# Ten unread 264-column products a layer placed in TensorE's waits, from the end of sample attention to the first chunk

**Profiler page.** One profiled execution on the slowest core, in us unless ns is written; L12 is line 12 of the kernel. 1 busy time (PEld: TensorE's weight loads), 2 busy tenths in 40 slices (PEclk: granted clock), 3 DMA queues, 4 the chain that ended last, 5 costly groups with the idle time before them and its releaser, 6 DMA issues.

```text
span 1689.2 us, 39730 instructions
## 1 busy us (share of the span) xinstructions
PE 1634.2 (97%) x14978; PEld 1487.5 (88%) x14978; DVE 1157.4 (69%) x2227; ACT 370.4 (22%) x966; POOL 110.8 (7%) x156
## 2 busy tenths in 40 slices
PE   7999999989999999999999999999799999999997
PEld 7999988668887889999999999876688878899997
DVE  7887746778581348887788876667876621688877
ACT  3221013542101312220022200144320033122200
POOL 0000000224000000000000000002420010000000
PEclk9999999999999999999999999999999999999999
DMA  7543832861277454452544546348404683444443
GB/s 270 191 165 143 280 122 104 260 210 32 105 251 274 153 197 150 163 204 96 210 177 168 217 140 229 129 126 264 159 4 170 232 302 125 175 175 159 158 145 112
DMA packets 70151, 293.40 MB, mean 174 GB/s; under 512 B 8577, under 2 KB 35394, under 8 KB 41714
## 3 DMA queue, kind: packets, MB, share of 16 engines
q1 hardware_dynamic: 60386, 235.33, 39.9%
q0 software_dynamic: 9616, 56.16, 9.1%
HBM read 282.86 MB, written 8.59 MB: 173 GB/s over the span
## 4 chain that ended last, share of the span: by engine, by line
PE 89%; DVE 7%; issue 1%; ACT 1%; DVEq 0%; POOL 0%; ACTq 0%; POOLq 0%
PE bank L676 48%; PE bank L423 37%; DVE arena L1772 3%; PE bank L1075 2%; PE bank L426 1%; PE bank L858 1%; ACT arena L1469 1%; DVE sq L1772 0%; DVE small L1772 0%; DVE arena L1787 0%; DVE rstd L1816 0%; DVE ring_a L1772 0%; DVE sq L1790 0%; PE bank L1064 0%; DVE arena L1784 0%
## 5 line engine op out<-in xcount | busy, mean ns | idle before, releaser
L676 PE MATMUL bank<-arena 128*128 128x132 f32 x3104 | 392.6, 276 | 0.0
L676 PEld LDWEIGHTS bank<-arena 128*128 128x128 f32 x3104 | 369.8, 190 | 0.8 <-ACT sq L1493 0.7
L1772 DVE TENSOR_TENSOR arena<-arena 128x512 f32<-128x512 f32 (+6 forms) x467 | 247.5, 530 | 58.1 <-ACT arena L1498 39.9
L1493 ACT ACTIVATE sq<-bank 128x132 f32<-128x132 f32 (+1 forms) x352 | 107.3, 308 | 441.9 <-PE bank L676 439.6
L423 PE MATMUL bank<-arena 64*64 64x64 f32 (+5 forms) x3568 | 182.6, 265 | 10.0 <-DVE arena L1772 3.4
L676 PE MATMUL bank<-hT,arena 128*128 128x132 f32 x1344 | 179.1, 276 | 3.3 <-ACT sq L1493 3.2
L423 PEld LDWEIGHTS bank<-arena 64*64 64x64 f32 (+3 forms) x3568 | 144.6, 133 | 42.4 <-issue 26.9
L423 PE MATMUL bank<-arena,ring_c 128*128 128x264 f32 (+1 forms) x768 | 174.3, 385 | 1.4 <-ACT arena L1469 1.4
L423 PEld LDWEIGHTS bank<-arena,ring_c 128*128 128x128 f32 x768 | 144.8, 190 | 29.1 <-issue 5.8
L676 PEld LDWEIGHTS bank<-hT,arena 128*128 128x128 f32 x1344 | 164.2, 190 | 4.0 <-ACT sq L1493 2.2
L676 PE MATMUL bank<-arena,ring_b 128*128 128x132 f32 x1408 | 166.9, 276 | 0.0
(11 more groups left out here) (174 smaller groups left out, 1624.2 us busy)
## 6 DMA issues: line engine op xcount, KB each, us to landing
ring_c<-in_blocks SPq DMA_DIRECT2D x56, 1024.0 KB, 4.9
ring_a<-in_ffn_gu SPq DMA_DIRECT2D x46, 1024.0 KB, 4.8
arena<-in_ffn_gu SPq DMA_DIRECT2D x40, 1024.0 KB, 4.8
ring_b<-in_ffn_down SPq DMA_DIRECT2D x32, 1024.0 KB, 5.0
arena<-in_pages SPq DMA_DIRECT2D x112, 144.0 KB, 3.5
ring_b<-in_ffn_down SPq DMA_DIRECT2D x16, 768.0 KB, 4.9
arena<-in_mem_k POOLq DMA_DIRECT2D x8, 1024.0 KB, 7.9
arena<-in_mem_v POOLq DMA_DIRECT2D x8, 1024.0 KB, 5.9
```

Of the source, the lines that this page charges most:

```text
L676: last = nc.tensor.matmul(out, tile_of(weights, k), rhs, start=start and k == 0, stop=stop and k == len(operands) - 1, skip_group_check=True)
L1493: signal(f"copied{k}").by(nc.scalar.activation(out, in_, ACT.Copy), times)
L1772: chain(nc.vector.tensor_tensor(out, a, b, op), out_of(done))
```

**Old kernel.**

| | before |
|---|---|
| three runs, us | 1714.06, 1713.20, 1690.12 (median 1713.2) |
| profiled execution, its own time | 1690.78 us |
| its span in the trace | 1689.2 us |
| mean granted TensorE clock | 0.991 |
| busy: TensorE, its weight loads | 1634.2 us (97%), 1487.5 us (88%) |
| busy: VectorE, ScalarE, GpSimd | 1157.4 us, 370.4 us, 110.8 us |
| chain that ended last | TensorE 89%, VectorE 7%, issue 1%, ScalarE 1% |

**Computes.**

```python
for l in range(DEPTH):                       # DEPTH = 2
    h = rmsnorm(x, norm_ffn1[l])
    x = x + 0.5 * swiglu_ffn(h, ...)
    h = rmsnorm(x, norm_mix[l])
    proj = h @ w_in[l]
    p_rwkv, shift_last = token_shift(proj[..., :RWKV_PROJ], shift0[l], shift_mu[l])
    o_rwkv, wkv_last = rwkv7_mix(p_rwkv, ...)     # 8 heads of 64, recurrence over the tokens
    q_lat, q_rope, c_kv, k_rope = mla_project(proj[..., RWKV_PROJ:], ...)
    o_lat = attend(l, q_lat, q_rope, c_kv, k_rope)  # prompt: causal; sample: 2048 paged past rows
    o_mla = jnp.einsum('bthc,chd->bthd', o_lat, w_uv[l])
    x = x + jnp.concatenate([o_rwkv, o_mla], axis=-1) @ w_out[l]
    x = x + memory_cross_attend(rmsnorm(x, norm_cross[l]), ...)
    x = x + 0.5 * swiglu_ffn(rmsnorm(x, norm_ffn2[l]), ...)
```

**Change tried.**

`keep_warm` products are put at seven places of TensorE's stream, ten products a layer (one of the places is in a loop of two). Two waits that were not there are put ahead of them at the places that use a bank earlier than it was used before: for the last prompt output before the last `turn` of sample attention, and for ScalarE's copy of the turned vectors out of bank 3 before the fresh weights.

```diff
--- before.py
+++ after.py
@@ -919,6 +919,7 @@
 
                 uv = sw("uv")
                 pe.wait_ge(*signal("olat_out").at(len(UNITS)))
+                keep_warm(1, 3)
                 pe.wait_ge(*signal("sample_out").at(1))
                 pe.wait_ge(*signal("gate_out").at(2))
                 for j in range(NJ):
@@ -995,6 +996,9 @@
                     signal("s_ready").by(last)
 
                 def turn(b):
+                    if b == NS - 1:
+                        pe.wait_ge(*signal("olat_out").at(units))
+                        keep_warm(2, 5)
                     wait_apart(pe, signal("s_exp_ready").at(b + 1))
                     if b:
                         wait_apart(pe, signal("pt_out").at(b))
@@ -1055,6 +1059,8 @@
                 wait_apart(pe, signal("s_weights").at(1))
                 signal("weights_turned").by(
                     tp(bank[2][:, 2 * P:2 * P + NS], s_wide.rearrange("p g r h -> p (g r h)"), NS))
+                wait_apart(pe, signal("sv_tok_ready").at(1))
+                keep_warm(1, 3)
                 pe.wait_ge(*signal("s_picked").at(1))
                 wait_apart(pe, signal("o_rows").at(NS))
                 out = bank[0][:, 0:NS * H]
@@ -1132,6 +1138,7 @@
                         wait_apart(pe, signal("rkr_ready").at(1))
                         for i in range(2):
                             if n == 5:
+                                keep_warm(1, 1)
                                 wait_apart(pe, signal("bonus_out").at(i + 1))
                             else:
                                 wait_apart(pe, signal("tok_out").at(9 + i))
@@ -1167,6 +1174,8 @@
                     for T in range(2):
                         k = 2 * (n - 1) + T + 1
                         wait_apart(pe, signal("y_out").at(k))
+                        if n == 1 and T == 1:
+                            keep_warm(3, 3)
                         if n == 1:
                             wait_apart(pe, signal("tok_out").at(2))
                             wait_apart(pe, signal("mk_out").at(T + 1))
@@ -1271,6 +1280,8 @@
                         wait_apart(pe, signal("bonus_out").at(4))
                     if n < 3:
                         new_keys(n)
+                        if n == 0:
+                            keep_warm(1, 7)
                         wait_apart(pe, signal("u_out").at(n + 1))
                         state(n)
                         if n == 0:
```

**Effect.**

| 21 executions each, in turn on one chip | before | after |
|---|---|---|
| median, us | 1703.34 | 1692.99 |
| mean, us | 1704.8 | 1693.0 |
| lowest to highest, us | 1690.12 to 1716.01 | 1690.01 to 1696.88 |
| at or below 1697 us | 4 | 21 |
| 1698 to 1709 us | 9 | 0 |

A forecast was written before the change was run, and what follows sets the result against it. It held that TensorE doesn't set the pace alone in the stretch, where VectorE's chain is 54.3 us busy, but does work without pause behind it. Terms -0.3 + 0.8 - 1.3, about -1 us; likeliest 1711 us, range 1686 to 1717.

The forecast's parts named there:

- the upper level: Whole kernel: earlier times lie on two levels, 1690 and 1714 us; nothing in the lower-level profile says what makes the upper.
- The sum was -0.8 us: Whole kernel: terms -0.3 + 0.8 - 1.3, stated as about -1 us off the measured median.
- the case that after falls on the lower level: Whole kernel: if the median of after falls on the lower of two levels, it reads about 1688 us.
- The dips behind the stretch: After the stretch, TensorE always busy: clock 0.95 and 0.90 lose 1.8 and 3.5 us; a quarter chance they move or go.
- Inside the stretch: End of sample attention to first chunk: VectorE's chain takes up the difference, so a better clock gives 0 to 0.5 us.
- the new wait on ScalarE's copy: Wait for the copy of turned vectors: ends at 362.2 us in layer 0, well ahead of where TensorE asks.
- The price of a product: Added products: two of 264 columns take 0.68 us with tail, about 0.23 us each in a row.
- the 0.8 us that was allowed: Cost term in the sum; added products sticking out of their waits were allowed 0 to 0.7 us a layer.
- the wait of 1.79 us: Before the second tile's XT products: three of the added products were said to enter this wait.
- The strongest way to a slower time: Products stick out at every place and the dips grow, 4 us in all, 1717 us; slower by over 2%: 0.01.

**Why the prediction was wrong.**

**Main cause of the measured outcome.** In an execution of the kernel before on the upper level (1714 us), TensorE's granted clock falls from 1.00 to 0.50 at the start of the first chunk of the RWKV part, in both layers, behind three waits of 0.55, 0.79 and 0.59 us on VectorE. It then stays there through the whole run of 176 chunk instructions, which takes 22.7 and 23.7 us instead of 13.6 us. The stretch from the first chunk to the output projection took 39.1 and 36.3 us in the two layers, against 25.1 and 26.1 us in an execution of 1691 us: 24.1 us more, where the whole spans differ by 23.5 us. The change takes this away. With only three unread products a layer, put into those three waits, all twelve executions lay between 1687 and 1694 us; with these three products in, alone or with others, 0 of 43 executions were above 1697 us, against 75 of 108 of the kernel before.

**The sum of the result.** Of 21 executions of before, nine lay 10.8 us and eight 22.2 us above the mean of the lowest four (1691.8 us): (9 x 10.8 + 8 x 22.2) / 21 = 13.1 us. All of that went. The additions cost about 1.3 us (after's mean is 1693.0 us, all on the lower level; a mean of four executions is a rough base). The net is 11.8 us of the mean and 10.35 us of the median.

**The step that failed: the upper level was put at nothing.** The three times at hand, 1690, 1713 and 1714 us, showed two levels, and the prediction said so; then it worked out the whole effect in a trace of the lower one, where the thing that the change removes doesn't happen. It wrote that nothing in the profile said what makes the upper level and left it at that, so its sum has no term for what the change could take from it. That term measured 13.1 us of the mean. A lead stood in its own figures: half clock was dear only behind the solve, where TensorE is busy all the time, and the 23 us between the levels is what some 46 us at half clock cost there.

**The forecast itself.** The sum was -0.8 us, which from 1713.2 us gives 1712.4 us; the 1711 us written as likeliest is 1.4 us lower without a term for it. The measured median of 1693.0 us is 18 us below 1711. Of these, 9.9 us are chance in the start: a median of three on the upper level, where 21 executions give 1703.3 us. The rest is the effect that was missed, 10.35 us instead of 2.2. That the time lies in the range of 1686 to 1717 us, and the change within 2%, came of a range that spanned both levels, not of the mechanism. The number named for the case that after falls on the lower level, 1688 us, had no chance of its own; that case happened in all 21 executions, with a median 5 us higher.

**The dips behind the stretch.** The prediction gave three chances in four that the half-clock time some 25 us after the last added product stays. In one trace of each kernel clock 0.95 became 1.00 in layer 0 and 0.90 stayed 0.90 in layer 1. Two traces don't tell whether the change did that. In the traces of parts of the change no pattern shows: with the three products inside the solve alone the dip of layer 1 was gone, with the three late ones alone both were there. And the loss that mattered was neither of these. It begins 1 to 3 us into the run of chunk products right behind the last added product, and that run had clock 1.00 in both layers of the trace that was read.

**Inside the stretch.** That half clock costs next to nothing from the end of sample attention to the end of the solve was right for the two executions of before at 1691 and 1714 us (63.1 and 63.0 us in layer 0), but not everywhere. In a third execution of before the stretch took 62.80 us at clock 0.97 and 63.56 us at 0.92; with products of 8 columns, not 264, in the three late waits it took 64.7 and 64.0 us at 0.92. So half clock seems to cost from nothing to almost 2 us there, as it falls, and not the 0 to 0.5 us that the prediction gave; this is read from a few traces and wasn't varied alone. It is small beside the 10 to 14 us a layer in the chunks. It was right that the new wait on ScalarE's copy of the turned vectors is over before TensorE gets there. The added products don't go into one bank that nobody reads, as the prediction had it, but into four that are used again, which is why two waits had to come with them.

**The price of a product.** The prediction took 0.23 us, from 0.68 us for a group of two instructions. In this float32 kernel two instructions are one product (three added products show as six), so a product costs 0.44 us in a row. Ten of them a layer were 4.4 us and not 2.3 us. Most of it still went into idle time: TensorE's busy time rose by 7.0 us in the profiled executions and the mean of the lower level by about 1.3 us, near the 0.8 us that was allowed. One place was also misread: the three products inside the solve don't stand in the wait of 1.79 us ahead of the second tile's products, but behind the first tile's next ones. There TensorE didn't wait at all in layer 0 of the profiled execution before, and 0.91 us in layer 1. In layer 1 of the profiled execution after, from the second tile's first-level products (1215.97 us) to the last transposes (1227.01 us) took 11.0 us, against 9.3 us before (1215.13 to 1224.39 us); part of it ran at half clock, and what the products alone cost there isn't separated.

**The strongest way to a slower time** (products stick out everywhere, 1717 us) did not happen, but a relative did in an experiment: three such products a layer in the projections, where TensorE never waits, gave 1706.9 us with every one of 12 executions above 1697 us.

**What is shown and what is open.** Shown: the level of an execution goes with the granted clock (correlation -0.98 over 86 executions of before), the loss sits in the chunk stretch (one trace of the upper level), and the three products in the late waits remove the upper levels. That the middle level, about 1702 us (nine of the 21 executions of before), is one layer at half clock is read from traces of two other kernels (products of 8 columns in the three late waits; three products in the projections), each with the fall in layer 0 alone. That it is the work of the products and not the mere instructions rests on fewer numbers: with 8 columns instead of 264 at the same three places, 4 of 11 executions stood above 1697 us, against 0 of 12. Open is why changes that leave the late waits empty, or nearly so, move the share as well: four products in attention gave 3 of 10, three inside the solve 2 of 12, all ten at 8 columns 2 of 10, and three in the projections 12 of 12. So part of the way from 75 of 108 to 0 of 43 may be such a shift, and the fair comparison for the late three is also with these: 11 of 43 without them, the projections left out. Nor do the waits bring the fall by themselves, as the executions on the lower level have them too. The other products shift when the late waits come; a dependence of the fall on that moment is argued from this, not shown. With three products in the projections, the same instructions with the same waits fell in layer 0 (23.0 us for the 176 instructions) and not in layer 1 (13.6 us) of one execution. The Trainium skill, "TensorE: Matmul & The Clock Gate", section "What's actually happening", says that the window in which the clock gate judges activity is free-running, so that the point at which the rate changes varies and "depends on where in the window your first matmul lands". The two layers of that execution agree with this, but don't test it. The Trainium skill's other statement there, that the gate gives two rates, half and full, is borne out around the fall in the 1714 us execution: 0.50 inside it, and 1.00 on both sides.

**What to carry to other kernels.**

Where repeated times of a kernel lie on levels, look at the granted clock of each execution first, and take a trace on each level before pricing a change: a trace of the lower level prices what is left, not what goes. TensorE-bound runs of small products that start behind a few short waits are where half clock is dear. Fill the last waits ahead of them first, and see whether the rest is needed: here three products did what ten did. A product added where the engine doesn't wait isn't free even in a kernel of 1700 us, since it may change how often the clock falls later.

**What the runs showed of the hardware that was not expected.**

- In the execution of 1714 us the clock fell, at 426.6 us, with no single wait of TensorE longer than 0.8 us in the 12 us ahead of it. The profile called the engine 85% busy from 420 to 424 us (3.41 of 4.00 us) and busy without a gap from 423.95 us on.
- At half clock, TensorE at 100% busy with 64 x 128 float32 products didn't get the clock back for 20 us; it came back at about 457 us in layer 0 and at about 1294 us in layer 1, both times after the run of 176, which ended at 446.6 and 1291.8 us.
- With three added products a layer of 0.44 us each, some 190 us ahead of the first chunk, 12 of 12 executions stood above 1697 us, where 14 of 22 of before did in the same set (75 of 108 in all). The cause is open.
- An execution's place in the range 1690 to 1716 us can be read from its mean clock alone: 0.990, 0.984 and 0.976 for no, one and two layers at half clock in the chunks (the count of layers read from one trace of the upper level, two of the middle level in other kernels, and two of the lower level).
